# Convolution taps of two of eight feature tiles on GpSimd, as products and sums over both tiles

**Trace summary.** How to read it: one execution, slowest core, us unless ns; L and a number is a source line. 1 busy time by engine, 2 the same in 40 slices (tenths; PEclk the granted TensorE clock), 3 DMA queues, 4 the chain that set the end, 5 groups by cost and what they waited for, 6 DMA issues and landing times. The chain is left out here.

```text
span 3155.8 us, 48924 instructions
## 1 busy us (share of the span) xinstructions
PE 2957.1 (94%) x19366; PEld 2700.1 (86%) x19366; DVE 2309.0 (73%) x4101; ACT 1480.3 (47%) x2301; POOL 434.3 (14%) x268
## 2 busy tenths in 40 slices
PE   6899998999999898999899999999899889999999
PEld 6798887878888787999789988888799879988887
DVE  4858996686899776894976677676599496556665
ACT  3354333434433344445654455554444564445554
POOL 0100000010000000697000000001189400000000
PEclk8999998999999999999999999999899999999999
DMA  6435554543455452555146677773255414555665
GB/s 198 161 127 184 204 201 147 199 171 128 173 200 200 154 202 91 166 183 167 46 145 233 221 245 247 273 264 127 101 165 181 131 41 161 184 179 195 192 194 164
DMA packets 125975, 547.96 MB, mean 174 GB/s; under 512 B 13715, under 2 KB 17972, under 8 KB 101300
## 3 DMA queue, kind: packets, MB, share of 16 engines
q1 hardware_dynamic: 125604, 544.30, 51.0%
q10 hardware_dynamic: 144, 0.52, 0.0%
HBM read 538.48 MB, written 6.29 MB: 173 GB/s over the span
## 5 line engine op out<-in xcount | busy, mean ns | idle before, releaser
L2018 PE MATMUL k_psN<-k_hhi,q_hi 128*128 128x256 f32 x2304 | 659.7, 286 | 0.9 <-ACT e_hv L2167 0.4
L2018 PE MATMUL k_psN<-k_hlo,q_hi 128*128 128x256 f32 x2304 | 653.7, 284 | 0.0
L2018 PE MATMUL k_psN<-k_hhi,q_lo 128*128 128x256 f32 x2304 | 653.5, 284 | 0.0
L2300 DVE TENSOR_TENSOR q_lo<-q_raw,q_hi 128x1024 fp32r<-128x1024 f32 x394 | 482.8, 1225 | 184.7 <-ACT q_hi L2109 183.7
L2109 ACT ACTIVATE q_hi<-q_raw 128x1024 fp32r<-128x1024 f32 x538 | 564.4, 1049 | 6.3 <-DMA q_raw<-down 3.7
L741 DVE TENSOR_TENSOR k_wlo<-k_raw,k_whi 128x2048 fp32r<-128x2048 f32 x158 | 361.1, 2289 | 151.0 <-ACT k_whi L568 150.9
L2018 PEld LDWEIGHTS k_psN<-k_hhi,q_hi 128*128 128x128 f32 x2304 | 445.1, 193 | 4.0 <-DVE k_hlo L2326 3.3
L2018 PEld LDWEIGHTS k_psN<-k_hlo,q_hi 128*128 128x128 f32 x2304 | 444.7, 193 | 0.0
L2018 PEld LDWEIGHTS k_psN<-k_hhi,q_lo 128*128 128x128 f32 x2304 | 443.9, 193 | 0.0
L568 ACT ACTIVATE k_whi<-k_raw 128x2048 fp32r<-128x2048 f32 x158 | 301.0, 1911 | 245.2 <-PE f_psA L420 106.7
L1999 POOL TENSOR_TENSOR q_lo<-q_raw,q_hi 128x1024 fp32r<-128x1024 f32 x144 | 370.2, 2582 | 83.6 <-ACT q_hi L2109 83.2
(11 more groups left out here) (354 smaller groups left out, 5413.1 us busy)
## 6 DMA issues: line engine op xcount, KB each, us to landing
k_raw<-ws SPq DMA_DIRECT2D x180, 1024.0 KB, 4.8
q_raw<-down SPq DMA_DIRECT2D x288, 512.0 KB, 3.5
q_raw<-up SPq DMA_DIRECT2D x256, 512.0 KB, 4.2
k_x<-ada SPq DMA_DIRECT2D x48, 512.0 KB, 3.5
e_ada<-ada SPq DMA_DIRECT2D x48, 512.0 KB, 5.1
out<-k_x SPq DMA_DIRECT2D x3, 1024.0 KB, 3.9
k_x<-out SPq DMA_DIRECT2D x3, 1024.0 KB, 6.9
k_x<-x SPq DMA_DIRECT2D x2, 1024.0 KB, 5.9
```

The lines of the kernel that those rows point to most:

```text
L2018: last = nc.tensor.matmul(psD(n), w, h, start=kt == 0 and i == 0, stop=kt == KT - 1 and i == 2)
L2300: V.tensor_tensor(lo[:, i % RING, :], raw[:, i % RING, :], hi[:, i % RING, :].bitcast(F32), ALU.subtract).then_inc(S["lo_dve"], 1)
```

**Timings so far.**

| | before |
|---|---|
| median of 3 runs | 3156.9 us (3152.51 to 3158.22) |
| span of the profiled execution | 3155.8 us |
| PE (TensorE) busy | 2957.1 us, 94% |
| DVE (VectorE) busy | 2309.0 us, 73% |
| ACT (ScalarE) busy | 1480.3 us, 47% |
| POOL (GpSimd) busy | 434.3 us, 14% |
| first layer, 300 to 440 us | PE 140.00, DVE 135.18, ACT 51.57, POOL 3.98 us busy |

**Computes.**

```python
def conv_module(u_glu, gate, dw, db, ln_g, ln_b):
    a, b = jnp.split(u_glu, 2, axis=-1)
    v = a * jax.nn.sigmoid(b)
    y = lax.conv_general_dilated(
        v, dw[:, None, :].astype(v.dtype), window_strides=(1,),
        padding=[(CONV_KERNEL // 2, CONV_KERNEL // 2)],
        dimension_numbers=('NWC', 'WIO', 'NWC'),
        feature_group_count=CONV_WIDTH) + db.astype(v.dtype)
    yf = y.astype(jnp.float32)
    mu = jnp.mean(yf, axis=-1, keepdims=True)
    var = jnp.mean(jnp.square(yf - mu), axis=-1, keepdims=True)
    yf = (yf - mu) * lax.rsqrt(var + EPS) * ln_g.astype(jnp.float32) + ln_b.astype(jnp.float32)
    y = jax.nn.silu(yf).astype(v.dtype)
    return y * jax.nn.silu(gate)
```

**Patch.** The taps of feature tiles 6 and 7 move from VectorE to GpSimd. GpSimd computes each tap over both tiles at once, as a product with the broadcast tap into one of two buffers and a sum into the result; the first tap goes straight into the result and the bias is added. It begins after its six reciprocal roots for the attention and before those of retention. VectorE keeps 6 x 31 taps, spread over the same steps. The mean and the centring wait for both engines.

```diff
+    taps_at = pb("f_taps", [P, 2, 2, T])
...
-                        pe.wait_ge(S[("conv_y", "conv_sq")[i]], 1)
+                        pe.wait_ge(S[("conv_y", "conv_sq")[i]], (2, 1)[i])
...
+                tapped = Steps(pool, S["pool_tap"])
+                pool.wait_ge(S["taps_set"], 1)
+                pool.wait_ge(S["acc_read"], by[("glu_a", 3)]["n"] + 1)
+                y = cy[:, 6:8, :]
+                for k in range(TAPS):
+                    w = par["dw"].rearrange("p (f n) -> p f n", n=TAPS)[:, 6:8, k:k + 1].to_broadcast([P, 2, T])
+                    v = vpad[:, 6:8, k:k + T]
+                    if k == 0:
+                        tapped.step(nc.gpsimd.tensor_tensor(y, v, w, ALU.mult))
+                        w = par["db"].rearrange("p (f n) -> p f n", n=1)[:, 6:8, :].to_broadcast([P, 2, T])
+                        tapped.wait()
+                        tapped.step(nc.gpsimd.tensor_tensor(y, y, w, ALU.add))
+                        continue
+                    product = taps_at[:, k % 2, :, :]
+                    if k > 2:
+                        tapped.wait(tapped.n - 2)
+                    tapped.step(nc.gpsimd.tensor_tensor(product, v, w, ALU.mult))
+                    tapped.wait()
+                    ins = nc.gpsimd.tensor_tensor(y, y, product, ALU.add)
+                    ins.then_inc(S["conv_y"], 1) if k == TAPS - 1 else tapped.step(ins)
                 for h in range(4):
                     pool.wait_ge(S["r_var"], h + 1)
...
-                own.step(V.tensor_scalar(par["dw"], par["dw"], 0.5, None, ALU.mult))
+                V.tensor_scalar(par["dw"], par["dw"], 0.5, None, ALU.mult).then_inc(S["taps_set"], 1)
...
-                taps_total = KT * TAPS
+                dve.wait_ge(S["taps_set"], 1)
+                taps_total = (KT - 2) * TAPS
...
-                        taps(min(known, int(taps_total * sum(tap_share[:s["u"] + s["nu"] - u_tap0]) / sum(tap_share))))
+                        taps(min(known, taps_total, int(taps_total * sum(tap_share[:s["u"] + s["nu"] - u_tap0]) / sum(tap_share))))
...
-                        dve.wait_ge(S["conv_y"], 1)
+                        dve.wait_ge(S["conv_y"], 2)
```

More of the change, by code:

```diff
@@ L307, in first_layer @@
         names = """diag_ready half_done tile_diag acc_read small_ready small_read
-            dve_step pool_step const_ready h_hi_ready tanh_ready bg_ready
-            a_sq a_ss a_rstd a_qn act_hi act_lo conv_y conv_sq conv_sd conv_u conv_t conv_p
+            dve_step pool_step pool_tap const_ready h_hi_ready tanh_ready bg_ready
+            a_sq a_ss a_rstd a_qn act_hi act_lo taps_set conv_y conv_sq conv_sd conv_u conv_t conv_p
             s_ready s_masked s_negmax s_exp s_sink pt_ready pt_read o_ready m_add m_sum m_hi m_lo ones_ready
```

**Forecast.** The prediction took TensorE to set the time in the first layers, with VectorE's work counting only where TensorE waits. Gains of 4 + 2 + 6 = 12 us gave 3145 us, 8 times in 10 between 3132 and 3155 us.

**Effect.** Slower: a run takes 1.2% more time than it did.

The kernel became slower: 3189.7 us (median of 4 runs, 3186.48 to 3195.99) against 3154.7 us for the kernel before, whose median is now over four runs. The ratio is 1.0119 with a 95% interval of 1.0098 to 1.014.

The account below looks back on a forecast made before the run.

Parts of the forecast that it names:

- So nothing waits for it.: GpSimd's 62 operations, about 80 us from 132 us, fit the 189 us before its next duty at 321 us, delaying nothing.
- GpSimd's price: Estimate of 1.3 us for each 128x512 GpSimd operation, from one of 128x1024 that took 2.58 us.
- The way to the slow side: GpSimd operations cost 3.45 us, end 25 us late for retention's first variance in each layer; about 3195 us; slower: chance 0.08.
- The gain from fewer taps on VectorE: In the first layers, 62 fewer multiply-adds on VectorE per layer shorten TensorE's waits and help its clock: 12 us in all.
- the two at the convolution's mean: At the convolution's mean in both layers: 4 us from a shorter TensorE wait and 2 us from a smaller clock drop.
- the 6 us for other waits: A third of TensorE's 17.5 us of waits for low halves (10.8 us) and masked scores (6.7 us) goes: 6 us.
- The wait before the mean: TensorE's 5.2 us wait before the convolution's mean shrinks to some 3.1 us: about 2 us per layer, 4 us in all.
- The clock at the mean: The clock drops less after a shorter wait at the convolution's mean: up to 2.6 us per layer, 2 us counted in all.

**Why the prediction was wrong.**

**The main cause.** While GpSimd works through its 62 products and sums, VectorE's instructions that have two inputs in SBUF take turns with them, one instruction each. A tap took 1.30 us instead of 0.41 us and a low half up to 3.35 us instead of 2.29 us. VectorE paces the kernel from about 130 us to the attention's first masked scores, so this stretch took 41.8 us instead of 21.1 us: TensorE stood idle for 20.3 us there instead of 2.7 us, and needed 3 us more for its work at a granted clock of 0.80 instead of 1.00. With GpSimd's taps left out (all but the first) and nothing else altered, the kernel took 3138.2 us, 12.8 us less than before the change; with them it took 35 us more. So the block costs about 48 us in two layers. That reading from SBUF is what is taken in turns was shown by memsets on GpSimd in the same place, which read nothing: taps stayed at their old length and the kernel took 3144.0 us, 7 us less than before the change. With GpSimd instructions that have one input in SBUF, a tap still took 0.77 us, so one such input is enough. That it is turns and not a shared bandwidth was shown by instructions of half the size: more GpSimd time (108 against 88 us), but 0.82 us for a tap and 3170.3 us in all. A subtraction on 128x4 numbers, which moves next to nothing, grew from 0.16 to 0.99 us beside the full-size products and sums.

The Trainium skill, page "SBUF — State Buffer", section "Who interferes with whom", states that a VectorE instruction with two SBUF inputs contends with a GpSimd instruction that reads SBUF, and not with one that only writes. The traces agree, with 1.30 against 0.41 us for a tap beside instructions that read, and 0.41 us beside memsets. The same page of the Trainium skill, section "Summary: rules for kernel authors", states that the second of the two to issue is blocked until the first finishes. The traces agree for long instructions: a low half of 2.29 us that began inside a sum took 3.35 us. For taps in a row they show somewhat less, 1.30 us where 0.41 us and a whole product or sum would make 1.46 or 1.71 us.

**"So nothing waits for it."** This is the step that failed: the cost of GpSimd's work to VectorE was put at nothing. The prediction asked whether GpSimd would be done in time for its own next duty, and priced its instructions for that: 1.3 us each, done in 80 us, with 189 us to spare. That held: 1.42 us each, done at 219.9 us, over 100 us ahead of the variance. But it never asked what these instructions do to the VectorE instructions beside them. The row that it used for GpSimd's price stands in another stage of the kernel, and gives nothing of VectorE's. The block was nevertheless there to be seen in that stage before the change, in the timelines of the two engines:

```profile
1312.82 2.38 POOL L1999 TENSOR_TENSOR q_lo<-q_raw,q_hi 128x1024 fp32r<-128x1024 f32 x1 [0.25 <-ACT q_hi L2109]
...
1312.96 3.32 DVE L2272 TENSOR_TENSOR e_hots<-e_bf,e_iota 128x1024 f32<-128x1024 f32 x1
1316.32 1.22 DVE L2274 TENSOR_TENSOR e_hots<-e_hots,e_tf 128x1024 f32<-128x1024 f32 x1
```

Two VectorE instructions of the same shape: the one that began inside GpSimd's took 3.32 us and ended 1.1 us after it, the other took 1.22 us.

**The way to the slow side**, GpSimd instructions of 3.45 us that end too late for retention's variance, about 3195 us, came near the measured time by accident. It named the sharing of memory with VectorE, but in the wrong direction: as a cost to GpSimd, not to VectorE. The mechanism as told didn't happen.

**The gain from fewer taps on VectorE**, 12 us in the prediction, came true: alone it measured 12.8 us, with an interval from 8 to 19 us. Of its terms only the two at the convolution's mean were read; the 6 us for other waits were not measured one by one.

**The wait before the mean**, expected to shrink from 5.2 to 3.1 us, not to vanish, measured 3.4 us, with four taps that took 1.67 us together behind the two sums. One tap less gives only 0.4 us of the 1.8 us; the rest is that VectorE came to the two sums 0.2 us after TensorE fell idle, and 1.6 us after it before the change.

**The clock at the mean**, counted with 2 us, gave 2.6 us, but all of it in one layer. Before the change the mean's 16 matmuls took 6.33 and 6.39 us in the two layers. In the changed kernel, after the same wait of 3.4 us in both layers, they took 3.69 us in the first, at a granted clock of 1.00, and 6.46 us in the second. With the taps left out it was the other way round: 6.75 us in the first layer, where the granted clock was 0.52, and 3.69 us in the second, again after 3.4 us each. 0.50 is the level of 1.2 GHz and 1.00 that of 2.4 GHz. So the length of the wait does not settle the clock here, and that the sum came out near 2 us is luck in part. What decided between the levels stays open.

**What to carry to other kernels.**

Before work goes to an idle GpSimd, list the VectorE instructions that will run beside it, and mark those with two inputs in SBUF: here a tap that met a product or a sum took 0.9 us longer, and a low half up to 1.1 us. Instructions with an input in PSUM (masked scores, gates) and reductions kept their time, so GpSimd's work belongs beside those, or where VectorE has idle time: begun some 20 us later, with the attention, the same taps left the kernel 0.2% slower than before the change and not 1.2%. Where they must overlap, shorter GpSimd instructions cost less here, even if they take longer in all: at half the size the kernel was 0.6% slower. Neither was faster than the kernel before the change.

**What the runs showed of the hardware.**

- The block grows with the length of the GpSimd instruction, and adds some 0.3 us less than that length to a tap (0.89, 0.41 and 0.36 us): a tap of 0.41 us took 1.30 us beside instructions of 1.05 to 1.30 us, 0.82 us beside ones of 0.61 to 0.74 us with two inputs, and 0.77 us beside ones of 0.62 us with one input. A subtraction on 128x4 numbers, 0.16 us alone, took up to 1.2 us beside the full-size products and sums.
- It goes both ways: a GpSimd product of 1.05 us took 3.08 us where it met a low half of 2.29 us. In the kernel whose taps began with the attention, a low half that began 0.09 us before a GpSimd sum kept its 2.29 us, and the sum took 3.36 us.
- GpSimd's instructions don't halve with their size: a product is 1.05 us for 128x512 and 0.61 us for 128x256, a sum 1.30 and 0.74 us.
- A VectorE copy of 128x256 from SBUF to SBUF, 0.29 us alone, took 1.08 us beside the products and sums. With memsets on GpSimd one copy took 1.97 us; it began beside a GpSimd sum that ended 0.94 us later, so at least the rest fell into the memsets. It was seen once in each layer, and another copy beside memsets took 0.29 us, so I leave it as a hint that this kind of copy can also wait for a GpSimd instruction that only writes.
